# Score products spread tile by tile through the gate stage, and the last gate block stored and loaded in parts

## The diff under test

One more score product (9, not 8) is made in the gate stage, so that two are left for the beginning of the expert stage. The first of the nine stands at the very start, where six matmuls on constants stood (`keep_warm`). The other eight are cut: one of a product's eight tiles follows each of the 64 gate groups. ScalarE keeps a product after the first pair that follows it. Of the table, blocks 0 to 6 of the first two chunks are loaded as soon as block 6 is stored, before the wait for block 7; of block 7 the 16 expert rows that these chunks need are stored first (256 KB), then loaded, and the rest of the block (1.75 MB) is stored behind them, ahead of the next U row. The expert stage's SyncE program no longer waits for the stores at its start; it loads the U rows first and then waits for the last store.

```diff
--- before.py
+++ after.py
@@ -1829,7 +1829,7 @@
 AHEAD = ACTS - 2
 BESIDE_QUERIES = PH
 BESIDE_CHOICE = 11
-BESIDE_GATES = 8
+BESIDE_GATES = 9
 AFTER_KEYS = BESIDE_QUERIES + BESIDE_CHOICE
 AFTER_GATES = AFTER_KEYS + BESIDE_GATES
 assert AFTER_GATES <= AHEAD
@@ -1887,14 +1887,20 @@
 
     def score_whole(self, pe, out, e):
 
-        pe.wait_ge(self.row_in[e % U_RING], 16 * (e // U_RING + 1))
-        pe.wait_ge(self.full_made, 1)
-        if e >= 2:
-            pe.wait_ge(self.kept, e - 1)
         for k in range(KD):
-            last = pe.matmul(out, self.rows[:, e % U_RING, k * P:k * P + P], self.whole()[:, k, :], start=k == 0,
-                             stop=k == KD - 1)
-        last.then_inc(self.scored, 1)
+            self.score_step(pe, out, e, k)
+
+    def score_step(self, pe, out, e, k):
+
+        if k == 0:
+            pe.wait_ge(self.row_in[e % U_RING], 16 * (e // U_RING + 1))
+            pe.wait_ge(self.full_made, 1)
+            if e >= 2:
+                pe.wait_ge(self.kept, e - 1)
+        last = pe.matmul(out, self.rows[:, e % U_RING, k * P:k * P + P], self.whole()[:, k, :], start=k == 0,
+                         stop=k == KD - 1, skip_group_check=True)
+        if k == KD - 1:
+            last.then_inc(self.scored, 1)
 
     def score(self, pe, out, e):
 
@@ -2508,7 +2514,7 @@
         .then_inc(v_in[e % V_RING], 16)
 
 
-def spread_gates(nc, b, a, l, u, gates_out, v_in):
+def spread_gates(nc, b, a, l, u, gates_out, v_in, g_in):
 
 
     GROUP = 4
@@ -2522,7 +2528,7 @@
     first_by_pool = [g for g in range(NG) if g % 16 in (1, 5, 9)]
     first_by_dve = [g for g in range(NG) if g not in first_by_act and g not in first_by_pool]
 
-    after = [8 * j + 5 for j in range(BESIDE_GATES)]
+    assert NG == KD * (BESIDE_GATES - 1)
 
     R1, R1A, R1P, R2 = 3, 2, 2, 4
     with ExitStack() as ctx:
@@ -2560,13 +2566,28 @@
                     load_v(b, a, l, sp, e, v_in)
                 for block in range(GATE_BLOCKS):
                     i = block % GATE_BUFFERS
+                    if block < GATE_BLOCKS - 1:
+                        sp.wait_ge(stored, PER_BLOCK * (block + 1))
+                        sp.dma_start(b.gates[block], gate_buffer(b, i)).then_inc(gates_out[i], 16)
+                        u.load(sp, [AFTER_KEYS + U_RING + block])
+                        continue
+                    for j in range(GATE_BUFFERS):
+                        sp.wait_ge(gates_out[j], 16 * len(range(j, GATE_BLOCKS - 1, GATE_BUFFERS)))
+                    for chunk in range(CHUNKS):
+                        load_gates(b, sp, chunk, g_in, 0, GATE_BLOCKS - 1)
                     sp.wait_ge(stored, PER_BLOCK * (block + 1))
-                    sp.dma_start(b.gates[block], gate_buffer(b, i)).then_inc(gates_out[i], 16)
+                    sp.dma_start(b.gates[block][:, 0:CHUNKS * CHUNK, :], gate_buffer(b, i)[:, 0:CHUNKS * CHUNK, :])\
+                        .then_inc(gates_out[GATE_BUFFERS], 16)
+                    sp.wait_ge(gates_out[GATE_BUFFERS], 16)
+                    for chunk in range(CHUNKS):
+                        load_gates(b, sp, chunk, g_in, GATE_BLOCKS - 1, GATE_BLOCKS)
+                    sp.dma_start(b.gates[block][:, CHUNKS * CHUNK:, :], gate_buffer(b, i)[:, CHUNKS * CHUNK:, :])\
+                        .then_inc(gates_out[i], 16)
                     u.load(sp, [AFTER_KEYS + U_RING + block])
 
             @block.tensor
             def _(pe):
-                keep_warm(pe, b, ps[:, PS - 1, 0, 0:2 * P], 6)
+                u.score_whole(pe, pu[:, AFTER_KEYS % 2, 0:TOK], AFTER_KEYS)
                 for g in range(NG):
                     if g in first_by_act:
                         j = first_by_act.index(g)
@@ -2590,9 +2611,8 @@
                         last = pe.matmul(ps[:, pair % PS, g % 2, i * NK:i * NK + NK], two[:, i, :], one[:, i, :],
                                          start=True, stop=True, skip_group_check=True)
                     last.then_inc(summed, 1)
-                    if g in after:
-                        e = AFTER_KEYS + after.index(g)
-                        u.score_whole(pe, pu[:, e % 2, 0:TOK], e)
+                    e = AFTER_KEYS + 1 + g // KD
+                    u.score_step(pe, pu[:, e % 2, 0:TOK], e, g % KD)
 
             @block.scalar
             def _(act):
@@ -2617,6 +2637,7 @@
 
                 first_rows(0)
                 first_rows(1)
+                u.keep(act, pu[:, AFTER_KEYS % 2, 0:TOK], AFTER_KEYS)
                 for pair in range(PAIRS):
                     block, place = divmod(pair, PER_BLOCK)
                     i, n = block % GATE_BUFFERS, 2 * GROUP * place
@@ -2630,9 +2651,10 @@
                     for j, before in enumerate(first_by_act[:-R1A]):
                         if before // 2 == pair:
                             first_rows(j + R1A)
-                    if 2 * pair + 1 in after:
-                        e = AFTER_KEYS + after.index(2 * pair + 1)
+                    if 2 * pair % KD == 0 and pair:
+                        e = AFTER_KEYS + 2 * pair // KD
                         u.keep(act, pu[:, e % 2, 0:TOK], e)
+                u.keep(act, pu[:, (AFTER_GATES - 1) % 2, 0:TOK], AFTER_GATES - 1)
 
             @block.vector
             def _(dve):
@@ -2653,10 +2675,10 @@
                         plain_first_rows(dve, first, first_made, first_by_dve, R1, first_by_dve.index(g))
 
 
-def load_gates(b, eng, chunk, g_in):
-
-    dst = b.gate_rows[:, chunk % CHUNKS].rearrange("p q i n -> p q (i n)")
-    src = b.gates[:, :, CHUNK * chunk:CHUNK * chunk + CHUNK, :].rearrange("q p i n -> p q (i n)")
+def load_gates(b, eng, chunk, g_in, first, end):
+
+    dst = b.gate_rows[:, chunk % CHUNKS, first:end].rearrange("p q i n -> p q (i n)")
+    src = b.gates[first:end, :, CHUNK * chunk:CHUNK * chunk + CHUNK, :].rearrange("q p i n -> p q (i n)")
     eng.dma_start(dst, src).then_inc(g_in[chunk % CHUNKS], 16)
 
 
@@ -2698,12 +2720,9 @@
                 weighed, w_high, w_low, v_high, v_low, summed, last_summed, gated, added), nc.Block() as block:
             @block.sync
             def _(sp):
-                first_u = AFTER_GATES + U_RING
-                for i in range(GATE_BUFFERS):
-                    sp.wait_ge(gates_out[i], gates_stored(i))
-                for chunk in range(CHUNKS):
-                    load_gates(b, sp, chunk, g_in)
+                first_u = AFTER_GATES - 1 + U_RING
                 u.load(sp, range(first_u, AHEAD + 2 + U_RING))
+                sp.wait_ge(gates_out[(GATE_BLOCKS - 1) % GATE_BUFFERS], gates_stored((GATE_BLOCKS - 1) % GATE_BUFFERS))
                 for s in range(-1, E):
                     if s >= 0 and s + AHEAD + 2 + U_RING < E:
                         u.load(sp, [s + AHEAD + 2 + U_RING])
@@ -2716,7 +2735,7 @@
                     if place == 0 and chunk and chunk + CHUNKS - 1 < E // CHUNK:
 
                         sp.wait_ge(weighed, CHUNK * chunk)
-                        load_gates(b, sp, chunk + CHUNKS - 1, g_in)
+                        load_gates(b, sp, chunk + CHUNKS - 1, g_in, 0, GATE_BLOCKS)
                     if s + loads_ahead in turn_of:
                         load_modulation(sp, a, raw, EXPERT_STEPS, turn_of.index(s + loads_ahead), part_in, part_used)
 
@@ -2762,7 +2781,7 @@
                     if e < E:
                         dve.wait_ge(u.kept, e + 1)
                         chunk, place = divmod(e, CHUNK)
-                        dve.wait_ge(g_in[chunk % CHUNKS], 16 * (chunk // CHUNKS + 1))
+                        dve.wait_ge(g_in[chunk % CHUNKS], 16 * (chunk // CHUNKS + 2))
                         dve.tensor_tensor(wt[:, e % 2, :].rearrange("p (q n) -> p q n", n=GATE_BLOCK),
                                           u.acts[:, e % ACTS, :].rearrange("p (q n) -> p q n", n=GATE_BLOCK),
                                           g[:, chunk % CHUNKS, :, place, :], ALU.mult).then_inc(weighed, 1)
@@ -2966,12 +2985,12 @@
                             norm(nc, b, a, l, 1, key_load, key_landed, 1, qtiles)
                             key_scores(nc, b, a, l, key_landed, u)
                         with sbuf(nc, "v_rows", [P, V_RING, D]) as b.v_rows, \
-                                early(nc, GATE_BUFFERS) as gates_out, \
+                                early(nc, GATE_BUFFERS + 1) as gates_out, \
                                 early(nc, V_RING) as v_in, early(nc, CHUNKS) as g_in:
                             b.gate_rows = b.wraw[:, 0:2, :].rearrange("p s n -> p (s n)")\
                                 .rearrange("p (c q i n) -> p c q i n", c=CHUNKS, q=GATE_BLOCKS, i=CHUNK)
                             with sbuf(nc, "third_gates", [P, NK * GATE_BLOCK]) as b.third_gates:
-                                spread_gates(nc, b, a, l, u, gates_out, v_in)
+                                spread_gates(nc, b, a, l, u, gates_out, v_in, g_in)
                             experts(nc, b, a, l, u, gates_out, v_in, g_in)
         while RETIRED:
```

## The program it belongs to

```python
def peer(h, wq, subkeys, u_tab, v_tab):
    def one(xt):
        q = (xt @ wq).reshape(t, PEER_HEADS, 2, PEER_DKEY // 2)
        s1 = jnp.einsum('thd,nd->thn', q[:, :, 0], subkeys[0])
        s2 = jnp.einsum('thd,nd->thn', q[:, :, 1], subkeys[1])
        v1, i1 = lax.top_k(s1, PEER_TOPK)
        v2, i2 = lax.top_k(s2, PEER_TOPK)
...
        sc, pos = lax.top_k(cand, PEER_TOPK)
        ids = jnp.take_along_axis(cidx, pos, axis=-1)
        g = jax.nn.softmax(sc, axis=-1).astype(xt.dtype)
        ue = u_tab[ids]
        ve = v_tab[ids]
        a = jax.nn.gelu(jnp.einsum('thkd,td->thk', ue, xt))
        return jnp.einsum('thk,thkd->td', g * a, ve)
```

## Baseline

| | before |
|---|---|
| time, median of 3 runs | 1889.17 us (1882.27 to 1892.11) |
| profiled execution, its time | 1874.39 us |
| profiled execution, span of the slowest core (6) | 1872.7 us |
| spans of the 8 cores | 1842.6 to 1872.7 us |
| PE busy | 1645.0 us (88%) |
| DVE busy | 1213.4 us (65%) |
| ACT busy | 751.8 us (40%) |
| DMA | 393.12 MB, mean 210 GB/s |

### One profiled run, no edit

How to read it: one execution, slowest core, us unless ns; L and a number is a source line. 1 busy time by engine, 2 the same in 40 slices (tenths; PEclk the granted TensorE clock), 3 DMA queues, 4 the chain that set the end, 5 groups by cost and what they waited for, 6 DMA issues and landing times. The chain is left out here.

```text
span 1872.7 us, 23842 instructions; the slowest of 8 cores (1842.6 to 1872.7 us)
## 1 busy us (share of the span) xinstructions
PE 1645.0 (88%) x8655; PEld 1337.0 (71%) x8655; DVE 1213.4 (65%) x2252; ACT 751.8 (40%) x1199; POOL 300.3 (16%) x275
## 2 busy tenths in 40 slices
PE   2789888988998998999999999999989988876765
PEld 2667667877997887998989999998768766652111
DVE  5576775675788653566666666665674567779844
ACT  1322644433225543444444444443443365552101
POOL 0150130002405520000000000000003220027660
PEclk9989978999999877999999999999999998998888
DMA  9675533863234556777777777764646435839995
GB/s 286 211 233 183 159 107 124 277 237 141 91 102 158 186 202 209 237 259 237 256 237 249 246 242 257 255 217 145 216 140 215 173 134 192 298 126 310 327 320 202
DMA packets 120189, 393.12 MB, mean 210 GB/s; under 512 B 18721, under 2 KB 46665, under 8 KB 106121
## 3 DMA queue, kind: packets, MB, share of 16 engines
q1 hardware_dynamic: 100729, 335.48, 53.4%
q0 software_dynamic: 15120, 55.06, 8.9%
q10 hardware_dynamic: 4224, 1.07, 0.4%
HBM read 371.95 MB, written 21.71 MB: 210 GB/s over the span
## 5 line engine op out<-in xcount | busy, mean ns | idle before, releaser
L1876 DVE TENSOR_TENSOR u_lo<-u_rows,u_hi 128x1024 fp32r<-128x1024 f32 x98 | 120.1, 1226 | 237.3 <-ACT u_hi L1869 237.3
L235 ACT ACTIVATE w_high<-w_raw 128x2048 fp32r<-128x2048 f32 x93 | 178.0, 1917 | 231.7 <-PE proj_acc L223 112.5
L245 DVE TENSOR_TENSOR w_low<-w_raw,w_high 128x2048 fp32r<-128x2048 f32 x90 | 210.8, 2351 | 88.2 <-ACT w_high L235 52.1
L221 PE MATMUL ps_act<-h_hi,u_hi 128*128 128x256 f32 x784 | 226.6, 289 | 0.0
L222 PE MATMUL ps_act<-h_lo,u_hi 128*128 128x256 f32 x784 | 224.2, 286 | 0.0
L223 PE MATMUL ps_act<-h_hi,u_lo 128*128 128x256 f32 x784 | 224.2, 286 | 0.0
L221 PE MATMUL expert_acc<-v_hi,w_hi 128*128 128x512 f32 x512 | 205.1, 401 | 9.7 <-DVE v_lo L2776 9.3
L222 PE MATMUL expert_acc<-v_lo,w_hi 128*128 128x512 f32 x512 | 202.4, 395 | 0.0
L223 PE MATMUL expert_acc<-v_hi,w_lo 128*128 128x512 f32 x512 | 201.4, 393 | 0.0
L1916 ACT ACTIVATE expert_acts<-ps_act 128x256 f32<-128x256 f32 x128 | 49.1, 384 | 372.8 <-PE ps_act L223 305.3
L2776 DVE TENSOR_TENSOR v_lo<-v_rows,v_hi 128x1024 fp32r<-128x1024 f32 x128 | 156.2, 1220 | 16.8 <-ACT v_hi L2744 16.8
(11 more groups left out here) (409 smaller groups left out, 3343.4 us busy)
## 6 DMA issues: line engine op xcount, KB each, us to landing
w_raw<-w_in_units_in SPq DMA_DIRECT2D x64, 1024.0 KB, 8.2
u_rows<-peer_u_turned_in SPq DMA_DIRECT2D x128, 512.0 KB, 4.5
v_rows<-peer_v_in SPq DMA_DIRECT2D x128, 512.0 KB, 4.9
w_raw<-w_mod_in SPq DMA_DIRECT2D x48, 512.0 KB, 5.7
w_raw<-gate_scratch SPq DMA_DIRECT2D x16, 1024.0 KB, 9.3
w_raw<-w_branch_units_in SPq DMA_DIRECT2D x12, 1024.0 KB, 6.4
gate_scratch<-w_raw SPq DMA_DIRECT2D x6, 2048.0 KB, 7.9
proj<-w_mod_in SPq DMA_DIRECT2D x16, 512.0 KB, 8.6
```

What stands on the lines that cost most here:

```text
L221: pe.matmul(out, ah, bh, start=first, stop=False, skip_group_check=True)
L235: act.activation(b.whi[:, n % b.spl, :], b.wraw[:, raw, :], ACT.Copy).then_inc(high, 1)
L245: dve.tensor_tensor(b.wlo[:, n % b.low_spl, :], b.wraw[:, (n + first) % RAW, :], b.whi[:, n % b.spl, :].bitcast(F32), ALU.subtract).then_i ...
L1876: eng.tensor_tensor(self.lo[:, e % 2, :], self.rows[:, e % U_RING, :], self.hi[:, e % 2, :].bitcast(F32), ALU.subtract).then_inc(self.low_ ...
```

## Forecast, written ahead of the run

The prediction took TensorE to bound the gate stage, and the chain of transfers to bound what follows. It summed +1.8 - 3 - 7 to about -8 us, giving 1881 us, range 1873 to 1889.

## On the chip

Run time went down by 1.1%.

| | before | after |
|---|---|---|
| time, median of 6 runs | 1886.78 us (1882.27 to 1892.11) | 1870.35 us (1865.80 to 1895.71) |
| ratio, 95% interval | | 0.9892 (0.9867 to 0.9917) |
| time of the profiled execution | 1874.39 us | 1866.94 us |

The kernel became 1.1% faster: about 20 us, with an interval of 16 to 25 us (the ratio's ends times 1886.78). The two highest of the six runs after were disturbed ones (the cores of one die ran at a lower clock) and are left out of the ratio.

What follows compares the result with a forecast made beforehand.

Steps and rivals of the forecast that it cites:

- the gain of the spreading: Gate stage: one tile after each group gives VectorE even demand, removing most of TensorE's 5.9 us first_key wait; about -3 us.
- the gain of the early loads: Behind the gate stage: last block's store to the U row's landing falls from 22 us to about 15; -7 us.
- The opening product: Start of gate stage: sixteen passes, about 7.3 us, replace twelve warming passes of 5.46 us; gates start 1.8 us later.
- One product fewer behind the stage: Behind the gate stage: 4.7 us less TensorE work, off the path since TensorE idled there.
- The strongest way to the other side: Store's large rest delays both U rows by the 7 us saved, opening product costs 1.8: about 1891 us; 0.05 slower.

## Looking back

### Why the gain was more than twice what was forecast

The forecast was about 8 us less, 1881 us (1873 to 1889), out of four steps. Measured were a median of 1870.35 us and a ratio of 0.9892 (0.9867 to 0.9917), about 20 us less. Two steps of the sum failed: the gain of the spreading was put at 3 us and was 13 us at full clock, and the gain of the early loads was put at 7 us and was about 1.

The main cause is the even spreading of the score products. With the last block stored and loaded whole and the warming matmuls kept, spreading the tiles alone cut the gate stage from 101.7 to 86.1 us and gave a ratio of 0.9910 (0.9872 to 0.9947). Without the spreading, the other part of the change left the stage at 100.2 us.

- **The spreading, forecast as 3 us: the mechanism was right, the term mis-sized by a factor of four to five.** Between two whole products TensorE has eight gate groups, each done in 0.89 us where it needn't wait (672.91 to 673.80 us on core 0 before), while VectorE needs 1.3 us a group for the one-hot rows (83 us for 64 groups), and only two pairs of rows fit ahead; while a whole product runs, VectorE fills the rings and then stands still (on core 0 it waited 21.3 us for TensorE to free a `second_key` row; 8.6 us after). Over the whole stage VectorE has about 83 us of work (160 `first_key` records at 0.278 us and 32 `second_key` at 1.21 us), which an even TensorE load of 86 us covers. Deeper rings alone (5 for 3 and 6 for 4), with whole products, showed that this is the cause: the stage fell to 87.9 us and TensorE's waits for `first_key`, one of the two kinds of one-hot rows, went. The Trainium skill, Perfetto Trace Analysis, section Optimization Strategy, says that the same gap repeating on the engine that should be full can mean too few buffers for the next tile, and that interleaving stretches with different limits may help; by these runs the trace agrees with both: 15 waits of at most 1.1 us went with the deeper rings and also with the spreading.
- **Where the 3 us came from.** The forecast took them from TensorE's wait of 5.9 us for VectorE's one-hot rows, of which it booked about half without a reason. The wait was read on the slowest core, and that core was granted 0.81 of the full clock for most of the stage. A slower TensorE waits less for VectorE, whose pace doesn't change: six other cores had the full clock and waited 9.1 us each. There the stage took 99.1 to 100.5 us and went to 86.5 to 87.0 us, 13 us less. On the two slow cores it went from 108 to 87 us, of which the clock is a part that the change didn't make. Even the listed 9.1 us was a lower bound, as the stage lost 13 us; from 590 to 680 us TensorE was listed as idle for 9.6 of 90 us. By the starts of its instructions TensorE's own work in the stage is about 85 us (an estimate: 64 groups of 0.89 us and eight products of 3.46 us, 680.49 to 683.95), so of the 99.6 us that the six cores took before, some 14 were waiting, part of it booked as busy.
- **The parts of the last block, forecast as 7 us: wrong.** The step was that the stretch from the last block's store to the cast of the U row, 22 us on the slowest core, would shrink to about 15. It took 22.4 us before and 21.6 us after in the mean of the 8 cores, and the first expert sum came 28.1 us behind the last gates, 28.9 before. Two things took the gain. The small store of 256 KB landed 10.0 us after its issue on core 0, behind the 1.75 MB of early loads. These had gone out only 2.3 us ahead of it, since the blocks now follow each other faster (5.1 us ahead on one core with the products whole, where the store took 6.4 us). The remaining 1.75 MB of the block then stood ahead of both U rows that the expert stage needs first. The cast of the first slipped from 10.1 to 20.1 us behind the last gates, and that of the second, which the first sum waits for, stayed at 22.6 us (23.4 before). With these two rows put ahead of that rest, and the small store issued in the expert stage, store to second cast took 15.3 us, the forecast's number, and the first sum came after 22.8 us, 5.4 us earlier than with the same program and the rest ahead: most of the 7 us was to be had, in another order. The Trainium skill, DMA: Bandwidth & Descriptors, section Queues, rings and completion order, says that each DMA engine takes the descriptors of one issuing queue in ring order. The trace agrees: the small store's first packet started 4.6 us after its issue on core 0 (3.7 to 5.3 by core; 0.8 us for the whole block before), and it took longer to land (10.0 us) than a block eight times as large before (at most 7.4 us, 686.98 to 694.41).
- **What the forecast did not see.** A wait that SyncE makes inside the gate stage's program holds back TensorE too at its end: on core 0 it stood idle for 13.0 us behind the gates instead of 2.5. With the small store moved into the next stage this idle time fell to 1.4 us and the first sum stayed at 28.2 us. It was a second hold of about the same length as the transfers, and taking it away alone gained nothing. With the products whole and the block in parts it came last, on all cores: the second U row was there before ScalarE could take it.
- **The opening product, forecast as 1.8 us of cost: right where the clock was low.** It cost 1.7 us (start of 6.2 us against 4.5 us with the warming matmuls) in traces where TensorE began it at a granted clock of 0.50 (core 0), the lower level of 1.2 GHz. In the trace of the change the clock was already at 0.99 there, and the start took 3.7 us, less than the 4.9 us before, so in that trace it cost nothing.
- **One product fewer behind the stage, forecast as off the path: right.** With three left and the block stored whole, the second U row's transfer ended 6.0 to 9.9 us after ScalarE had begun to wait for it. The first sum came 1.1 us later than with two, within the scatter of the cores (26.7 to 33.2 us).
- **The strongest way to the other side** was that the large rest of the store delays the U rows by what the early loads save, and that the kernel ends slower. The first half is what happened; it ended faster nonetheless since the spreading was worth so much more.

What stays open: the stages account for 15.4 us on the six cores at full clock (12.8 in the gate stage, 1.2 at its start, 1.4 behind it) and 17.0 us in the mean of all cores (15.0, 1.2 and 0.8), and the timed gain is about 20 us (16 to 25). Whether the difference is more than noise isn't shown. Stretches that the change doesn't touch differed by 13.7 and 5.7 us between the two profiled executions at different granted clocks, so one trace of each can't place a few us.

### What to carry to other kernels

Where a producer and TensorE have nearly equal work over a stage, spread TensorE's other work as finely as the rings allow, or deepen the rings: repeated waits of about 1 us each for a producer that is itself idle at other times are the sign. Price such waits on a core at full clock, as a throttled core hides them. A transfer moved earlier gained here only once the rows that the next stage needs first were no longer behind the bulk of it (first sum after 22.8 us, not 28.2). Follow the row that ends last: the first one slipped by 10 us and cost nothing, as the second was due later anyway. And a wait for a transfer at the end of a stage's program holds the next stage back (13.0 us of idle TensorE), though removing it gains only where no other hold is as long.

### What the runs showed of the hardware that was not expected

The granted clock of TensorE in the gate stage did not simply follow its load. Before, six cores had 1.00, at 80 of 90 us busy on core 0, and two had 0.81 for most of the stage; core 6:

```profile
640.00:650.00 10.00, 9.79 (x57) 8.94 (x57) 7.62 (x19) 5.96 (x12) 9.12 (x8) 0.81 0.79 265
```

After, from 600 to 670 us all eight were busy for 69.3 to 69.9 of 70 us, and their median gate matmul took 275 ns, as on the cores with 1.00 before (307 to 308 ns on the two others). In no run with the spread products did a core's median differ from 275 or 276 ns. Nor did it in the two runs with whole products (the block in parts, and the deeper rings), so the two cores at 0.81 stand in one trace, and why their clock fell is not shown.
